# Residual loaded by halves of its columns over two queues, with the first products between two groups of turns

## What was changed

The residual is loaded in two halves of its columns: the first from SyncE's queue, the second from ScalarE's queue, behind the two small tables of the bias; the second half of the first weight unit also goes to ScalarE's queue. TensorE turns the two groups of the first half, does the products of the first half unit, and then turns the other two groups. There are 16 warm-up turns instead of 32. On ScalarE the rounding of the first half unit goes ahead of the split of `x`, the second unit's ahead of the split of the second half, and the third unit's ahead of three of the copies of the residual; the broadcast of the inverse norms goes ahead of a rounding. VectorE multiplies the second half by its gain after the first low part, and scales the heads of `in0` ahead of the low parts of later units.

```diff
@@ signals
-        self.io_x = nc.alloc_semaphore("x_loaded")
+        self.io_x = [nc.alloc_semaphore(f"x_loaded_{half}") for half in range(2)]
@@ TensorE
         PE.wait_ge(k.first_hi, 1)
         first_pass(0, (0, 1), 0, x, start=True)
+        turns("mix", (2, 3), (k.io_x[1], 16))
         PE.wait_ge(k.hi_done, 1)
...
-    warm(18, 4)
+    warm(6, 6)
...
-    turns("mix", (0, 1, 2, 3), (k.io_x, 16))
-    warm(14, 2)
+    turns("mix", (0, 1), (k.io_x[0], 16))
+    warm(10, 2)
     first_products(X)
...
-    PE.wait_ge(*k.x_kept.all("mix"))
+    PE.wait_ge(*k.x_kept.at("mix", 0))
...
     PE.wait_ge(k.line_kept, 1)
+    PE.wait_ge(*k.x_kept.all("mix"))
     broadcast("mix")
@@ VectorE
-    for n in range(4):
+    for n in range(2):
         gained("mix", n, k.XG)
     for n in range(2):
         gained_lo("mix", n, k.XG)
     V.wait_ge(k.first_hi, 1)
     V.tensor_tensor(k.w_lo[:, 0, 0:1024], ...)
+    for n in range(2, 4):
+        gained("mix", n, k.XG)
...
-    product("in1", 1)
-    heads_kept("in0")
+    product("in1", 1, lambda _: heads_kept("in0"))
     heads_kept("in1")
@@ ScalarE
     nc.scalar.dma_start(k.hot[:, :], k.t["bucket_one_hot"]).then_inc(k.io_table, 16)
-    gained_hi("mix", k.XG, (0, 1))
+    rows = k.t["x"].rearrange("(t p) d -> p t d", p=P)
+    nc.scalar.dma_start(k.xn[:, :, 512:D], rows[:, :, 512:D]).then_inc(k.io_x[1], 16)
+    nc.scalar.dma_start(k.w_raw[:, 0, 1024:UNIT], k.t["weights"][0][:, 1024:UNIT]).then_inc(k.loaded[0], 16)
+    def residual_rows(n):
+        tok, k0, m = TURNS["mix"][n]
+        A.wait_ge(*k.turned.at("mix", n))
+        A.activation(k.x[:, k0:k0 + m, tok * P:(tok + 1) * P], ..., ACT.Copy).then_inc(k.x_kept.sem, 1)
     A.wait_ge(k.first_loaded, 16)
     A.activation(k.w_hi[:, 0, 0:1024], k.w_raw[:, 0, 0:1024], ACT.Copy).then_inc(k.first_hi, 1)
+    gained_hi("mix", k.XG, (0, 1))
     A.wait_ge(k.loaded[0], 16)
     A.activation(k.w_hi[:, 0, 1024:UNIT], k.w_raw[:, 0, 1024:UNIT], ACT.Copy).then_inc(k.hi_done, 1)
     split["n"] = 1
+    hi(2)
     gained_hi("mix", k.XG, (2, 3))
-    hi(2)
...
-    for n, (tok, k0, m) in enumerate(TURNS["mix"]):
-        A.activation(k.x[:, k0:k0 + m, tok * P:(tok + 1) * P], ..., ACT.Copy).then_inc(k.x_kept.sem, 1)
-    A.wait_ge(k.io_x, 16)
+    residual_rows(0)
+    hi(3)
+    for n in range(1, 4):
+        residual_rows(n)
+    for half in range(2):
+        A.wait_ge(k.io_x[half], 16)
     squares("mix", k.xn, D, k.mem_squares)
...
+    broadcast("mix")
     product("in1", 1)
-    broadcast("mix")
@@ SyncE
-    nc.sync.dma_start(k.xn[:, :, :], k.t["x"].rearrange("(t p) d -> p t d", p=P)).then_inc(k.io_x, 16)
+    nc.sync.dma_start(k.xn[:, :, 0:512], rows[:, :, 0:512]).then_inc(k.io_x[0], 16)
     nc.sync.dma_start(k.w_raw[:, 0, 0:1024], k.t["weights"][0][:, 0:1024]).then_inc(k.first_loaded, 16)
-    nc.sync.dma_start(k.w_raw[:, 0, 1024:UNIT], k.t["weights"][0][:, 1024:UNIT]).then_inc(k.loaded[0], 16)
```

More of the change, by code:

```diff
@@ L2566, in scalar_program @@
     nc.scalar.dma_start(k.hot[:, :], k.t["bucket_one_hot"]).then_inc(k.io_table, 16)
-    gained_hi("mix", k.XG, (0, 1))
+    rows = k.t["x"].rearrange("(t p) d -> p t d", p=P)
[4 more added lines that the diff above has]
+        A.wait_ge(*k.turned.at("mix", n))
+        A.activation(k.x[:, k0:k0 + m, tok * P:(tok + 1) * P], bank[4 + n][:, :].rearrange("p (k t) -> p k t", k=m),
+                     ACT.Copy).then_inc(k.x_kept.sem, 1)
     A.wait_ge(k.first_loaded, 16)
     A.activation(k.w_hi[:, 0, 0:1024], k.w_raw[:, 0, 0:1024], ACT.Copy).then_inc(k.first_hi, 1)
+    gained_hi("mix", k.XG, (0, 1))
     A.wait_ge(k.loaded[0], 16)
@@ L2579, in scalar_program @@
     A.activation(k.hot_r[:, :], k.hot[:, :], ACT.Copy, scale=8.0).then_inc(k.act_once.sem, 1)
-    for n, (tok, k0, m) in enumerate(TURNS["mix"]):
-        A.activation(k.x[:, k0:k0 + m, tok * P:(tok + 1) * P], bank[4 + n][:, :].rearrange("p (k t) -> p k t", k=m),
-                     ACT.Copy).then_inc(k.x_kept.sem, 1)
-    A.wait_ge(k.io_x, 16)
+    residual_rows(0)
[4 more added lines that the diff above has]
+        A.wait_ge(k.io_x[half], 16)
     squares("mix", k.xn, D, k.mem_squares)
```

## The program it belongs to

```python
h = rms_norm(x, mix_norm_g)                      # x: 256 x 1024
proj = jnp.einsum('bsd,de->bse', h, w_in)        # w_in: 1024 x 3072
qa, ka, va, qb, kb, vb = jnp.split(proj, IN_SPLITS, axis=-1)
# two attentions (8 heads and 4 pairs of heads) with a bias by distance,
# then w_out, cross attention, a gated feed-forward,
# then a second block (RWKV layer, feed-forward, latent attention, feed-forward)
```

## Where the time went without the edit

| | before |
|---|---|
| time, median of 3 runs | 1140.2 us (1138.8 to 1141.82) |
| the profiled execution's own time | 1139.26 us |
| its span | 1137.8 us |
| TensorE busy | 1109.0 us, 97% of the span |
| VectorE busy | 732.9 us, 64% |
| ScalarE busy | 570.4 us, 50% |
| chain that ended last | PE 84%, DVE 7%, ACT 4%, issue 2% |
| weight units of 1024 KB, median from issue to landing | 4.8 us |
| residual `xn`, 1024 KB, from issue (0.73 us) to landing | 5.4 us |

### Profiler output for the unedited kernel

How to read it: one execution, slowest core, us unless ns; L and a number is a source line. 1 busy time by engine, 2 the same in 40 slices (tenths; PEclk the granted TensorE clock), 3 DMA queues, 4 the chain that set the end, 5 groups by cost and what they waited for, 6 DMA issues and landing times.

```text
span 1137.8 us, 22464 instructions
## 1 busy us (share of the span) xinstructions
PE 1109.0 (97%) x9821; PEld 1058.0 (93%) x9821; DVE 732.9 (64%) x1046; ACT 570.4 (50%) x771; POOL 65.3 (6%) x130
## 2 busy tenths in 40 slices
PE   8999999999999999999799999999999999999998
PEld 8898899899999999988688999999987899999998
DVE  5557777555755556668887856555578875655553
ACT  6355655354444445674344544444476764444443
POOL 2400112000000000100000000000012000000000
PEclk9999999999999999999899999999999999999999
DMA  7933455435555555533000655555554235555551
GB/s 266 316 147 137 156 189 185 148 112 186 185 185 185 185 185 194 175 144 111 2 4 3 199 185 185 185 185 186 185 192 179 75 112 176 185 185 185 185 188 47
DMA packets 29861, 182.68 MB, mean 161 GB/s; under 512 B 3591, under 2 KB 6872, under 8 KB 8900
## 3 DMA queue, kind: packets, MB, share of 16 engines
q1 hardware_dynamic: 24608, 174.07, 42.7%
q0 software_dynamic: 1888, 4.75, 1.5%
q10 hardware_dynamic: 3268, 2.43, 0.7%
HBM read 180.18 MB, written 1.07 MB: 159 GB/s over the span
## 4 chain that ended last, share of the span: by engine, by line
PE 84%; DVE 7%; ACT 4%; issue 2%; DMA 1%; POOL 1%; ACTq 0%; DVEq 0%; POOLq 0%
PE bank L686 82%; DVE w_lo L1539 2%; ACT w_hi L2407 1%; DMA w_raw<-in_weights 1%; PE bank L875 1%; PE bank L700 1%; DVE inverse L2297 1%; DVE inverse_t L2322 0%; DMA bias_rows<-bias_lines 0%; PE bank L690 0%; PE bank L1261 0%; ACTq L2596 0%; ACT squares_n L2732 0%; DVE x_channels_lo L1637 0%; ACT x_channels_hi L2481 0%
## 5 line engine op out<-in xcount | busy, mean ns | idle before, releaser
L1539 DVE TENSOR_TENSOR w_lo<-w_raw,w_hi 128x2048 fp32r<-128x2048 f32 x157 | 358.1, 2290 | 180.7 <-ACT w_hi L2407 180.2
L2407 ACT ACTIVATE w_hi<-w_raw 128x2048 fp32r<-128x2048 f32 x161 | 306.6, 1914 | 109.6 <-DMA w_raw<-in_weights 104.4
L686 PE MATMUL bank<-x_channels_hi,w_hi 128*128 128x256 f32 x1424 | 229.8, 284 | 2.8 <-DVE w_lo L1539 1.1
L686 PE MATMUL bank<-x_channels_lo,w_hi 128*128 128x256 f32 x1424 | 227.2, 283 | 0.0
L686 PE MATMUL bank<-x_channels_hi,w_lo 128*128 128x256 f32 x1424 | 220.3, 278 | 0.0
L686 PEld LDWEIGHTS bank<-x_channels_hi,w_hi 128*128 128x128 f32 x1424 | 195.2, 191 | 6.1 <-issue 4.3
L686 PEld LDWEIGHTS bank<-x_channels_lo,w_hi 128*128 128x128 f32 x1424 | 193.3, 190 | 0.1
L686 PEld LDWEIGHTS bank<-x_channels_hi,w_lo 128*128 128x128 f32 x1424 | 190.9, 189 | 0.0
L686 PE MATMUL bank<-hidden_hi,w_lo 128*128 128x256 f32 x528 | 103.3, 284 | 0.0
L686 PE MATMUL bank<-hidden_hi,w_hi 128*128 128x256 f32 x528 | 102.1, 280 | 0.0
L686 PE MATMUL bank<-hidden_lo,w_hi 128*128 128x256 f32 x528 | 101.7, 280 | 0.0
(11 more groups left out here) (457 smaller groups left out, 1535.7 us busy)
## 6 DMA issues: line engine op xcount, KB each, us to landing
w_raw<-in_weights SPq DMA_DIRECT2D x163, 1024.0 KB, 4.8
mem_rows<-in_mem POOLq DMA_DIRECT2D x2, 1024.0 KB, 6.3
xn<-in_x SPq DMA_DIRECT2D x1, 1024.0 KB, 5.4
w_raw<-in_weights SPq DMA_DIRECT2D x2, 512.0 KB, 8.8
bias<-bias_rows ACTq DMA_DIRECT2D x2, 512.0 KB, 9.1
bias<-bias_rows ACTq DMA_DIRECT2D x1, 1024.0 KB, 10.9
out<-xn SPq DMA_DIRECT2D x4, 256.0 KB, 2.5
wide_masks<-in_triangle_masks POOLq DMA_DIRECT2D x1, 832.0 KB, 8.5
```

The costliest lines, as they stand in the source:

```text
L686: return nc.tensor.matmul(out, lhs, rhs, start=start, stop=stop)
L1539: V.tensor_tensor(k.w_lo[:, s, :], k.w_raw[:, s, :], k.w_hi[:, s, :].bitcast(F32), ALU.subtract).then_inc(k.lo_done, 1)
L2407: A.activation(k.w_hi[:, s, :], k.w_raw[:, s, :], ACT.Copy).then_inc(k.hi_done, 1)
```

## Measured

Change in run time: +0.64%.

The changed kernel takes 1146.9 us, median of four runs (1146.55 to 1147.76), against 1139.66 us before, now the median of four runs as well (1138.8 to 1141.82): the ratio is 1.0064, 95% interval 1.0052 to 1.0076, so it is slower by 7.2 us. The profiled execution took 1146.73 us with a span of 1145.4 us.

What follows compares the result with a forecast made beforehand. The prediction took the start to be bound by loading and the rest by TensorE products; 0.7 us lost on the second half unit less waits of 1.1 and 0.5 us gave -0.9 us: 1139.3 us, between 1136.0 and 1142.5.

Steps and rivals of the forecast that it cites:

- The start is bound by loading, and the second half unit decides: Start of the kernel: products of the second half unit's two blocks wait for its load, landed at 10.8 us before.
- Two queues share about evenly, so the second half unit lands at 11.5 us: Loads at the start: with SyncE's and ScalarE's queues sharing evenly, it lands at 11.5 us instead of 10.8, losing 0.7 us.
- TensorE, idle until then, starts at a slow pace: Start, adverse case: half unit near 14 us, slow TensorE costs some 2 us more, about 1144 us; slower by over 0.3%: 0.10.
- Two later waits go: Waits of 1.10 us for the third unit's low part and 0.49 us, helped by earlier scaling of in0's heads, should go.
- What is lost at the start reaches the end nearly whole: Behind the first 37 us, closely packed TensorE products should carry a gain or loss at the start nearly whole to the end.

## Afterwards

### Why the prediction was wrong

The prediction was 1139.3 us, 0.9 us faster, between 1136.0 and 1142.5 us; measured were 1146.9 us against 1139.66 us.

**Main cause.** Half the residual and the second half of the first weight unit were put on ScalarE's queue, in rows of 2 and 4 KB, while SyncE's queue went on with whole units in rows of 8 KB that were not yet needed. From 8 us on the DMA engines took the two queues' packets one for one (84 to 83 between 8 and 10 us), so ScalarE's queue got 0.15 MB there and SyncE's 0.66 MB. The second half unit was rounded at 18.15 us instead of 10.86 us, 7.3 us late. Two runs show this as the cause: with both transfers back on SyncE's queue ahead of the units, and all else as changed, the kernel took 1138.1 us, faster than before by 1.6 us; with the transfers where the change put them, but units 1 to 3 loaded in rows of 2 KB, it took 1141.4 us. So the place of the transfers costs 8.8 us, and 5.5 of these are the length of the rows; the other 3.3 us stay even at nearly equal shares. The Trainium skill, in "DMA: Bandwidth & Descriptors", section "Queues, rings and completion order", says that a DMA engine goes round the queues that have work and changes over only between packets; the counts above agree.

**"The start is bound by loading, and the second half unit decides": right.** The chain of waits of the kernel after runs through that transfer, issued at 2.64 us and landed at 18.1 (start us, us, what):

```profile
2.64 15.49 DMA w_raw<-in_weights
...
18.15 1.06 ACT w_hi L2585
...
19.26 37.78 PE bank L686 x246
```

**"Two queues share about evenly, so the second half unit lands at 11.5 us": the step that failed.** It landed at 18.1 us and was rounded 7.3 us late, where the prediction's sum had a loss of 0.7. The share was taken from one number, a unit that landed in 8.5 us beside the loads of the bias where 4.8 us is usual. The packets by queue could have warned. This is the kernel before, where q1 carries the unit and q10 the bias, at 34 to 36 us, 36 to 36.5 us and 37 to 38 us (packets, MB, share of 16 engines):

```profile
q1 hardware_dynamic: 85, 0.70, 85.1%
q10 hardware_dynamic: 87, 0.09, 12.7%
...
q1 hardware_dynamic: 20, 0.16, 73.5%
q10 hardware_dynamic: 22, 0.02, 12.7%
...
q10 hardware_dynamic: 564, 0.33, 105.8%
q1 hardware_dynamic: 4, 0.02, 5.9%
```

While both queues have packets they go one for one, and the unit's rows of 8 KB take 0.70 MB against 0.09 for the bias's rows of about 1 KB. By 36.5 us about 120 of the unit's 128 rows have come, and from 37 us on the bias has the engines nearly to itself. Nor did the unit move at all at first: it was issued at 30.0 us, and from 30 to 33 us only q10 has packets. So the 8.5 us were a wait, a stretch one for one and a tail, and no even share of bytes anywhere. The change put the short rows on the side that everything waited for. An even share would not have saved the number either: with the units cut to rows of 2 KB the bytes were nearly even (0.44 MB against 0.37 between 8 and 10 us), and the half unit still landed at 13.3 us, not 11.5.

**"TensorE, idle until then, starts at a slow pace": named only as the way to the other side, and it came.** That way had the half unit near 14 us and some 2 us for the pace, about 1144 us, and slower by over 0.3% had a chance of 0.10. From the end of the rounding to the second unit's products it took 7.39 us (19.21 to 26.60) against 4.84 before (11.92 to 16.76), 2.55 us more, at a granted clock of 0.50 to 0.64 of full speed, the lower of the two levels of 1.2 and 2.4 GHz in much of it. With TensorE kept busy through the wait by 68 more warm-up turns the clock stayed at 1.00 and these products took 4.83 us (19.11 to 23.94), so the stage's cost is shown; how much of it reaches the end is not, since that run lost its lead to a later stall and ended at 1149.3 us, and another, which filled the wait with nine wide products, ended at 1146.4 us (1144.97 to 1149.32), not clear of the changed kernel's 1146.9.

**"Two later waits go": right.** The wait of 1.10 us ahead of `in1` and that of 0.49 us ahead of `in2` are both gone. They are gone too with the two transfers back on SyncE's queue, where `in1` begins at 22.68 us and `in2` at 34.60; that kernel's 1.6 us under the kernel before is in line with the 1.1 + 0.5 us of the sum. The gain is not unconditional: with TensorE kept busy through the wait, and so earlier at `in2`, a wait of 0.5 to 0.8 us for the heads came back there. The account against the kernel before: second half unit 7.29 us late; second unit's products 9.84 us late (26.60 less 16.76); `in1` 8.66 us (32.78 less 24.12); `in2` 8.06 us (44.70 less 36.64). The span is 7.6 us longer, the median time 7.2 us.

**"What is lost at the start reaches the end nearly whole": right here,** 7.6 of the 8.06 us. It is no rule for every lead: of one of 2.65 us at 30 us, made by filling the wait with wide products, 0.83 us went at once in the wait ahead of `in2`, and 0.95 us was left at 455 us.

### What to carry to other kernels

A second queue is no fast lane. A transfer that everything waits for, put there beside a queue full of bulk loads, gets a share by the length of its rows against theirs; put it ahead of the bulk on the same queue (1138.1 us here), or cut the bulk's rows (1141.4 us); holding the bulk back was not tried. Before trusting a share, read packets and bytes of each queue in stretches so short that both have work in all of each, not one landing time. With the transfers in their place the new order of the rest was worth 1.6 us: a change can hold a gain and a larger loss, and one run that takes back a single part tells them apart. And a wait on TensorE costs more than its length, where the clock falls behind it.

### What the runs showed of the hardware

Packets of two queues were taken one for one while both had rows to move: 84 to 83 with rows of 8 KB against 2 KB, 85 to 87 with 8 KB against about 1 KB, 207 to 214 with 2 KB against 2 and 4 KB (SyncE's queue first). Once one queue had almost nothing left, the other took nearly all the packets (564 to 4 in 1 us). ScalarE's queue had moved nothing by 6 us of a transfer issued at 2.17 us, and a unit issued at 30.0 us beside the bias moved nothing before 33 us; why, no run here tells. After 5.5 us without work TensorE was granted a clock of 0.58, 0.50 and 0.64 in the stretches of 4 us from 14, 18 and 22 us, and it was back at 1.00 only in the stretch from 26 us on, though it had been at work from 19.26 us. In one run a single weight unit landed 2.1 us later than usual at a point where ScalarE had other work right behind it; TensorE idled 1.04 us, and its clock was 0.76 and 0.81 in the two stretches of 4 us that followed.
